# Prompt attention of a hybrid decoder step: masked decay rows kept in two copies by GpSimd, and a later place for an addition on VectorE

### What does this kernel compute?

```python
def fox_attend(q, qc, qpos, k, v, kc, kpos):
    scale = q.shape[-1] ** -0.5
    s = jnp.einsum('bqhd,bkhd->bhqk', q, k, preferred_element_type=F32) * scale
    s = s + jnp.transpose(qc, (0, 2, 1))[..., None] - jnp.transpose(kc, (0, 2, 1))[:, :, None, :]
    s = jnp.where((kpos[None, :] <= qpos[:, None])[None, None], s, -jnp.inf)
    p = jax.nn.softmax(s, axis=-1)
    return jnp.einsum('bhqk,bkhd->bqhd', p.astype(v.dtype), v)
```

### What does the change do?

The forgetting group's decay row is kept in two copies for each head. Query block i uses copy i % 2, in which GpSimd has added the mask to the block on the diagonal; once block i's scores are done, GpSimd copies the plain values back from the other copy. So each chunk of up to 512 columns has one piece of bias. The one operation of GpSimd on 128x1024 for each head is dropped, and the decay row is loaded twice. `add_halves` moves from the end of an even iteration to the next odd iteration, behind the bias additions of that iteration and ahead of its scaling.

```diff
-    cumf, foxdiag = [z.take(1024) for _ in range(2)], [z.take(SEQ, 8) for _ in range(2)]
+    fox_rows = [[z.take(SEQ) for _ in range(2)] for _ in range(2)]
...
         if kind == "fox":
-            off = min(n, i * P - a)
-            whole = [(0, off, cumf[h % 2][:, a:a + off])] if off > 0 else []
-            return whole + ([(n - P, P, foxdiag[h % 2][:, i, :])] if a + n == L else [])
+            return [(0, n, fox_rows[h % 2][i % 2][:, a:a + n])]
...
         def load_decay(h):
-            e.dma_start(cumf[h % 2], bcast(decay_rows[8 * h:8 * h + 8], SEQ)).then_inc(*E.moved(f"cumf{h % 2}_in", ("cumf", h)))
+            for copy in fox_rows[h % 2]:
+                e.dma_start(copy, bcast(decay_rows[8 * h:8 * h + 8], SEQ)).then_inc(*E.moved(f"cumf{h % 2}_in", ("cumf", h)))
...
             if d % 2 == 0:
-                e.wait_ge(*E.at(("foxdiag", h)))
+                e.wait_ge(*E.at(("diagonal masked", h, i)))
+                if i >= 2:
+                    e.wait_ge(*E.at(("row restored", h, i - 2)))
...
+            if it >= 5 and it % 2:
+                add_halves(it - 4)
             if 2 <= it <= n:
                 normalise(it - 1)
-            if it >= 4 and it % 2 == 0:
-                add_halves(it - 3)
+        add_halves(n - 1)
...
+        def mask_diagonal(h, i):
+            row = fox_rows[h % 2][i % 2][:, i * P:(i + 1) * P]
+            tt(row, row, C["diagmask"], ALU.add).then_inc(*E.done(("diagonal masked", h, i)))
+
...
-            if d % 16 == 0:
-                if h == 0:
-                    e.wait_ge(*E.at(("cumf", h)))
-                    tt(foxdiag[h % 2], cumf[h % 2].rearrange("p (t k) -> p t k", t=8), C["diagmask"].unsqueeze(1).to_broadcast([P, 8, P]), ALU.add).then_inc(*E.done(("foxdiag", h)))
+            if d == 0:
+                e.wait_ge(*E.at(("cumf", 0)))
+                e.tensor_copy(fox_rows[0][1], fox_rows[0][0]).then_inc(*E.done())
+                e.wait_ge(*E.own())
+                mask_diagonal(0, 0)
+                mask_diagonal(0, 1)
+            if kinds[0] == "fox" and i + 2 < 8:
+                mask_diagonal(h, i + 2)
+                e.wait_ge(*E.at(("scores", d, 0)))
+                used, plain = (fox_rows[h % 2][x][:, i * P:(i + 1) * P] for x in (i % 2, 1 - i % 2))
+                e.tensor_copy(used, plain).then_inc(*E.done(("row restored", h, i)))
             if d % 16 == 9 and h + 1 < H:
                 e.wait_ge(*E.at(("cumf", h + 1)))
-                tt(foxdiag[(h + 1) % 2], cumf[(h + 1) % 2].rearrange("p (t k) -> p t k", t=8), C["diagmask"].unsqueeze(1).to_broadcast([P, 8, P]), ALU.add).then_inc(*E.done(("foxdiag", h + 1)))
+                mask_diagonal(h + 1, 0)
+                mask_diagonal(h + 1, 1)
```

More of the change, by code:

```diff
@@ L2069, in first_decay_rows @@
             e.wait_ge(*E.own())
-            c_ = cumf[h % 2]
+            c_ = fox_rows[h % 2][0]
             for g in range(2):
```

### Where does the old version spend its time?

How to read it: one execution, slowest core, us unless ns; L and a number is a source line. 1 busy time by engine, 2 the same in 40 slices (tenths; PEclk the granted TensorE clock), 3 DMA queues, 4 the chain that set the end, 5 groups by cost and what they waited for, 6 DMA issues and landing times.

```text
span 1261.7 us, 22191 instructions
## 1 busy us (share of the span) xinstructions
PE 1133.6 (90%) x8047; PEld 675.4 (54%) x8047; DVE 735.6 (58%) x1732; ACT 419.0 (33%) x985; POOL 172.2 (14%) x189
## 2 busy tenths in 40 slices
PE   6999999999999999888788889999829999999970
PEld 4676776867866455666565664545423333333320
DVE  6935665855745012578889773436775443344786
ACT  4322524424323010347777771312301110111431
POOL 0122031210311000210000000000000111112243
PEclk9999999999999999979999999999859999999995
DMA  9851030130201303221620007400467978577994
GB/s 288 263 141 31 21 83 3 37 64 20 85 1 52 122 5 63 97 56 29 171 62 2 18 19 211 140 39 17 144 237 258 339 260 291 210 257 255 345 329 160
DMA packets 127320, 164.84 MB, mean 131 GB/s; under 512 B 32257, under 2 KB 101201, under 8 KB 127222
## 3 DMA queue, kind: packets, MB, share of 16 engines
q1 hardware_dynamic: 112070, 109.91, 28.9%
q0 software_dynamic: 15152, 53.60, 11.7%
HBM read 226.35 MB, written 36.47 MB: 208 GB/s over the span
## 4 chain that ended last, share of the span: by engine, by line
PE 75%; DVE 13%; DMA 4%; issue 3%; ACT 2%; SPq 1%; POOL 0%; DVEq 0%; POOLq 0%; ACTq 0%
PE act L743 18%; PE vec L1366 10%; PE vec L778 8%; PE vec L1092 8%; PE vec L753 5%; PE vec L999 4%; PE act L1014 3%; PE vec L794 2%; DVE arena L2107 2%; PE vec L1379 2%; PE act L1379 2%; DMA arena<-x_rows,arena 2%; PE act L1026 2%; DVE arena L2123 1%; PE act L1039 1%
## 5 line engine op out<-in xcount | busy, mean ns | idle before, releaser
L743 PE MATMUL act<-arena 128*128 128x352 f32 x768 | 236.9, 463 | 1.2 <-ACT arena L1460 1.2
L743 PEld LDWEIGHTS act<-arena 128*128 128x128 f32 x768 | 143.1, 190 | 77.6 <-ACT arena L1460 1.7
L1366 PE MATMUL vec<-arena 128*64 128x512 f32 x768 | 172.8, 601 | 1.6 <-DMA arena<-in_exp_w 1.6
L1092 PE MATMUL vec<-arena 128*128 128x512 f32 x256 | 112.9, 594 | 0.8 <-DVE arena L2132 0.8
L1366 PEld LDWEIGHTS vec<-arena 128*64 128x64 f32 x768 | 53.4, 138 | 101.6 <-issue 99.9
L778 PE MATMUL vec<-arena 128*128 128x512 f32 (+1 forms) x256 | 100.3, 546 | 0.0
L1604 ACT COPY arena<-act 128x64 f32<-128x64 f32 (+7 forms) x256 | 70.9, 361 | 50.6 <-PE act L1014 50.5
L1614 ACT ACTIVATE arena<-arena 128x640 f32<-128x640 f32 (+15 forms) x128 | 82.3, 657 | 10.0 <-DVE arena L2107 9.1
L2457 DVE TENSOR_SCALAR arena<-arena 128x256 f32<-128x256 f32 x24 | 7.1, 296 | 129.3 <-ACT arena L1711 129.3
L1092 PEld LDWEIGHTS vec<-arena 128*128 128x128 f32 x256 | 47.4, 189 | 58.2 <-issue 56.8
L2107 DVE CUSTOM_DVE_ANT_0 arena<-vec,arena 128x128 f32<-128x128 f32 (+6 forms) x168 | 68.9, 430 | 16.1 <-PE vec L999 5.8
(11 more groups left out here) (461 smaller groups left out, 1875.3 us busy)
## 6 DMA issues: line engine op xcount, KB each, us to landing
arena<-in_exp_w SPq DMA_DIRECT2D x192, 512.0 KB
arena<-in_exp_w SPq DMA_DIRECT2D x48, 1024.0 KB
y_rows<-arena POOLq DMA_DIRECT2D x24, 512.0 KB, 6.0
arena<-in_w_in SPq DMA_DIRECT2D x16, 512.0 KB, 6.7
arena<-in_x_prompt SPq DMA_DIRECT2D x8, 512.0 KB, 6.4
x_spill<-arena POOLq DMA_DIRECT2D x8, 512.0 KB, 3.2
arena<-x_spill SPq DMA_DIRECT2D x8, 512.0 KB, 5.1
arena<-in_cache_fox_kv SPq DMA_DIRECT2D x16, 256.0 KB, 3.5
```

Source lines behind the costliest of these rows:

```text
L743: last = mm(bk[:, 0:n], W[k % 2][:, c, m * P:(m + 1) * P], xT[:, c, a:a + n], start=c == 0, stop=c == NC - 1)
L1092: last = mm(bk[:r], src, Wo[half][:, c, :], start=c == 0, stop=c == NC - 1)
L1366: last = mm(gu_bank[p][o], xgT[p][:, c, o], Wgu[:, slot, c, :], start=c == 0, stop=c == NC - 1)
```

### What were the times without the change?

| what | value |
|---|---|
| time, median of 3 runs | 1268.99 us (1268.25 to 1269.88) |
| the profiled execution's own time | 1263.59 us |
| its span | 1261.7 us |
| TensorE busy | 1133.6 us (90%) |
| VectorE busy | 735.6 us (58%) |
| ScalarE busy | 419.0 us (33%) |
| GpSimd busy | 172.2 us (14%) |
| bias additions (L2107) without their reads of the accumulator, first and last start | 539.8 to 746.9 us |
| `add_halves` (L2132), first and last start | 557.8 to 756.1 us |

### Did it help?

Slower: a run takes 1.9% more time than it did.

| kernel | time, median | ratio to the kernel before, 95% interval |
|---|---|---|
| before | 1268.62 us (4 runs, 1267.09 to 1269.88) | 1 |
| the change | 1292.23 us (4 runs, 1289.94 to 1294.46) | 1.0187 (1.0165 to 1.0208) |

The change makes the kernel 24 us slower. The profiled execution's span grew from 1261.7 to 1290.2 us, 28.5 us. From the first to the last addition of the halves the kernel before takes 198.3 us (557.8 to 756.1) and the change 222.9 us (560.9 to 783.8): 24.6 us of the 28.5 lie inside the attention loop. Another 3.1 us lie ahead of the first addition, and from the last addition to the end the two differ by under 1 us.

The account below looks back on a forecast made before the run. The prediction saw no engine full in the attention, with VectorE leading (133 of 160 us) and TensorE next (131). Its terms, -7.1 - 2 + 5 = -4 us, gave 1265 us, range 1258 to 1273.

Parts of the forecast that it names:

- The bias instructions: In the attention, on VectorE's path: 24 bias instructions fewer over four heads, 0.29 us each, 7.1 us saved.
- The gain of the new place: At the addition of the halves: VectorE, instead of waiting there, can first take the next scores; 2 us gained.
- The loss of the new place: Next even unit's value products begin 1.2 us later; 0.3 us left in each of 16 large rounds, about 5 us.
- GpSimd off the path: Some 56 short GpSimd instructions and a second load of each decay row, two rounds ahead, add nothing to the path.
- The rival: Delayed products close a loop through scores, transposes, value products, bias work: 0.5 us lost in 32 rounds, 1276 us; slower 0.22.

### Why was the prediction wrong?

The measured cause is this. A round is two units of the attention loop, an even and an odd one. One PSUM bank holds the value products of a round, and TensorE may begin the next even unit's products only once VectorE has added the odd half out of it. The change put that addition behind VectorE's bias work for the next odd unit. That bias work itself waits for TensorE's scores, which TensorE issues behind the value products. So addition, value products, even scores, VectorE's even bias, its scaling and the odd bias became one ring, with a second way round over TensorE's odd scores, which the odd bias needs too. The ring is longer than the work of either engine: in one round at full clock it took 8.29 us, with TensorE busy for 6.37 and VectorE for 6.50. With the addition moved and nothing else, the kernel took 1296.32 us against 1265.35; with the change whole but the bank released by ScalarE, 1261.29 us.

- **The bias instructions: a gain as forecast, but a smaller one.** The prediction counted 24 instructions at 0.29 us, 7.1 us saved, nearly all on VectorE's path. Bias pieces and GpSimd's part alone, without the moved addition, took 1258.70 us against 1265.35, 0.40% (0.19 to 0.62%) or about 5 us by the ratio of runs. Not all of this is the instructions': in the trace of before VectorE's instructions stood still for 1.0, 1.9 and 2.1 us beside three long GpSimd operations that the change drops (below). How much belongs to which was read from traces, not run apart.
- **The gain of the new place, 2 us: not seen.** VectorE's idle time ahead of the addition did fall. With the bank released by ScalarE, so that the place could help without the wait, the kernel took 1261.29 us, no better than the 1258.70 us with the addition in its old place.
- **The loss of the new place, 5 us: the step that failed.** The prediction saw that the value products would begin some 1.2 us later and said that TensorE's waits for scaled probabilities would absorb most of it, leaving 0.3 us in each of 16 large rounds. Those waits did shrink, from 23.3 to 10.9 us, as the rows of TensorE's transposes show, before and then after. But the idle time ahead of the value products grew from 0.8 to 32.8 us, so 12 us of slack stood against 32 us of new waiting.

```profile
L1014 PE MATMUL act<-arena 64*128 64x64 f32 x880 | 45.9, 232 | 34.4 <-DVE arena L2123 23.3 <-ACT arena L1604 11.2
```

```profile
L1013 PE MATMUL act<-arena 64*128 64x64 f32 x880 | 46.5, 234 | 22.5 <-ACT arena L1603 11.1 <-DVE arena L2124 10.9
```

  The slack lay at one place of TensorE's queue and the delay at another, with a full circle of work behind it, so little of one could pay for the other. Between the whole change and the change with the addition put back, first to last addition differ by 33.2 us (222.9 and 189.7), where the prediction had 5 less 2.
- **The size of it comes in two parts.** In the 22 rounds in which both of these kernels had the full clock the change lost about 15 us, 0.7 us each. In the other 9 rounds it lost about 18 us, and in seven of these the mean granted clock of the change was between 0.59 and 0.82. Over the loop TensorE spent about 31 us at the lower of its two levels with the change, 11 us before and 5 us with the addition put back. The prediction did not think of the clock. Idle time of TensorE stands ahead of these falls, and the two kernels that had the moved addition with the bank held had the most of them (31 and 47 us). That the idle time sets them off is not shown: no run held the clock apart, and the trace of the kernel whose bank ScalarE released, without any wait for the bank, still had 17 us of the lower level. The Trainium skill says of loops: "Whether your matmuls stay warm is determined by **your loop nest**" (TensorE: Matmul & The Clock Gate, section Loop structure matters more than you think). These traces agree as far as the order of work changed and the mean clock from 560 to 760 us with it, from 0.98 before to 0.92 after.
- **GpSimd off the path: right.** With all of its short instructions in it and the addition in its old place the kernel is faster than before (1258.70 us against 1265.35). Only the first mask was waited for, 2.9 us once; the kernel before lost about as much at that place, where an instruction of VectorE (L2044) took 2.69 us and its later run 0.35.
- **The rival was the right mechanism.** The prediction named the ring as the way to the slow side, with 0.5 us lost in each of 32 rounds and 1276 us, and gave slower a chance of 0.22. It should have been the main case. Added up along TensorE's side of the ring (value products, even scores, transposes, odd value products, odd scores, then odd bias and addition), the rows of one round of before were there to be read:

```profile
680.31 0.43 DVE L2107 CUSTOM_DVE_ANT_1 arena<-vec,arena 128x256 f32<-128x256 f32 x1
...
680.54 0.32 PE L1026 MATMUL act<-arena 128*64 128x128 f32 x1
...
681.60 0.08 DVE L2107 DVE_READ_ACCUMULATOR2_ANT arena<- 128x1 f32 x1
...
685.92 1.07 PE L999 MATMUL vec<-arena 64*128 64x384 f32 x6
```

  From the value products to the odd scores that round took 5.38 us (680.54 to 685.92), one odd score 0.55 us (the 64x384 mean of before, 546 ns), the odd bias 1.37 us (680.31 to 681.68) and the addition 0.28 us. That is an estimate of 7.6 us against the round of 7.26, before any fall of the clock. The same round of the change measured 8.29 us: the estimate leaves out the handovers between the engines and VectorE's own side of the ring.

### What carries over to other kernels?

Before an instruction that releases a buffer is moved behind other work, write down every ring that it then belongs to, through every engine back to itself, and add up its durations. If one of these sums is above the present round, expect the move to cost at least the difference, whatever slack the engines show elsewhere: here 12 us of slack at another place of TensorE's queue did not prevent a loss of 24. Slack counts only where it stands in the queue between the delayed point and the next one that waits. If the late place is wanted, release the buffer early with another engine: one 0.26 us copy a round on ScalarE took this kernel from 1292.23 to 1261.29 us, and so gave back what the late addition had cost.

### What did the runs show of the hardware?

A long GpSimd operation stopped some VectorE instructions until its own end, and others not at all. Timeline of the kernel before (start us, duration us; the first row is two instructions with a short gap or none):

```profile
619.56 2.80 DVE L2123 TENSOR_SCALAR arena<-arena 128x512 f32<-128x512 f32 x2
619.59 2.34 POOL L2620 TENSOR_TENSOR arena<-arena 128x1024 f32<-128x1024 f32 x1 [18.69 <-DMA arena<-decay_rows]
622.39 0.28 DVE L2132 TENSOR_TENSOR arena<-arena,act 64x128 f32<-64x128 f32 x1
622.41 0.20 PEld L1014 LDWEIGHTS act<-arena 64*128 64x128 f32 x4 [3.17 <-DVE arena L2123]
```

Two scalings of 128x512 take 0.88 us together in an undisturbed round (at 616.14 us); here they take 2.80, and TensorE waits 3.17 us behind them. A second such operation at 653.30 us held an instruction on 128x2 values for 2.28 us, which takes 0.16 us elsewhere:

```profile
653.30 2.37 POOL L2620 TENSOR_TENSOR arena<-arena 128x1024 f32<-128x1024 f32 x1
...
653.39 2.28 DVE L2117 SCALAR_TENSOR_TENSOR arena<-arena 128x2 f32<-128x2 f32 x1
```

Bias additions, which read PSUM and SBUF, kept their time beside a third one (0.43 and 0.48 us from 564.80 us on, where GpSimd ran from 564.67 to 567.02), while the 128x2 instruction behind them again ended only with it, after 1.12 us:

```profile
564.67 2.35 POOL L2620 TENSOR_TENSOR arena<-arena 128x1024 f32<-128x1024 f32 x1 [24.97 <-DMA arena<-decay_rows]
564.80 0.43 DVE L2107 CUSTOM_DVE_ANT_1 arena<-vec,arena 128x256 f32<-128x256 f32 x1
...
565.39 0.48 DVE L2107 CUSTOM_DVE_ANT_1 arena<-vec,arena 128x256 f32<-128x256 f32 x1 [0.16 <-DVE arena L2107]
...
565.92 1.12 DVE L2117 SCALAR_TENSOR_TENSOR arena<-arena 128x2 f32<-128x2 f32 x1
```

The Trainium skill has it that a VectorE instruction with two SBUF inputs and a GpSimd instruction that reads SBUF exclude each other for a whole instruction, and so do a VectorE instruction in a 2-port mode and any of GpSimd's, while a VectorE instruction with at most one SBUF input outside these modes is free of GpSimd (SBUF — State Buffer, section Who interferes with whom). The rows agree for the 128x2 instruction, which has two SBUF inputs (2.28 us), and for the bias additions, which have one (0.43 and 0.48 us); in which mode the scalings ran no run here shows. With GpSimd's work in short pieces (128x128, 0.29 us for a copy and 0.48 us for an addition of the mask) and the addition of the halves in its old place, the twelve scalings of 128x512 are back at 487 ns on average, from 667 ns. In the same two traces the twelve scalings of 128x128 grew from 287 to 331 ns, which no run explains.
